# Second MLP's down projection by seven block products in place of eight

**Profile.** One profiled execution on the slowest core, in us unless ns is written; L12 is line 12 of the kernel. 1 busy time (PEld: TensorE's weight loads), 2 busy tenths in 40 slices (PEclk: granted clock), 3 DMA queues, 4 the chain that ended last, 5 costly groups with the idle time before them and its releaser, 6 DMA issues.

```text
span 1157.0 us, 13947 instructions
## 1 busy us (share of the span) xinstructions
PE 1136.5 (98%) x5336; PEld 935.8 (81%) x5336; DVE 623.1 (54%) x844; ACT 375.4 (32%) x583; POOL 75.1 (6%) x58
## 2 busy tenths in 40 slices
PE   8999999999999999999999998899999999999998
PEld 7788888888888888888888776678888888888887
DVE  5765654743643643655555578945643543543542
ACT  6221233321321321234332467734321221222221
POOL 0000012000000000012210221113000000000000
PEclk9999999999999999999999999999999999999999
DMA  7433333333333333333322301103333233233232
GB/s 182 92 96 109 91 92 109 91 94 106 91 94 107 90 92 108 90 93 99 102 91 73 109 2 37 37 26 100 96 108 110 73 110 109 73 109 109 74 97 84
DMA packets 196965, 105.77 MB, mean 91 GB/s; under 512 B 12592, under 2 KB 190768, under 8 KB 196912
## 3 DMA queue, kind: packets, MB, share of 16 engines
q1 hardware_dynamic: 195872, 105.03, 31.8%
q10 hardware_dynamic: 1040, 0.00, 0.0%
HBM read 102.93 MB, written 2.10 MB: 91 GB/s over the span
## 4 chain that ended last, share of the span: by engine, by line
PE 93%; DVE 3%; issue 1%; ACT 1%; DMA 1%; SPq 0%; ACTq 0%; DVEq 0%
PE ps L387 78%; PE ps L539 9%; PE ps L561 2%; DVE nmax L1172 1%; PE ps L622 1%; PE ps L600 1%; DMA kv<-in_x 1%; PE ps L612 0%; ACT w_hi L704 0%; DVE h L1208 0%; PE ps L581 0%; PE ps L515 0%; DVE rinv L1182 0%; PE ps L504 0%; PE ps L405 0%
## 5 line engine op out<-in xcount | busy, mean ns | idle before, releaser
L387 PE MATMUL ps<-h,w_hi 128*128 128x512 f32 x1664 | 514.7, 390 | 3.2 <-DVE w_lo L943 1.7
L387 PEld LDWEIGHTS ps<-h,w_hi 128*128 128x128 f32 x1664 | 310.6, 188 | 67.9 <-DVE h L1208 1.8
L387 PE MATMUL ps<-h,w_lo 128*128 128x512 f32 x832 | 323.9, 389 | 0.0
L387 PE MATMUL ps<-ah,w_hi 128*128 128x512 f32 x1024 | 315.9, 390 | 0.0
L704 ACT ACTIVATE w_hi<-w_raw 128x1024 fp32r<-128x1024 f32 x191 | 200.0, 1053 | 267.1 <-DMA w_raw<-in_w_up 110.6
L943 DVE TENSOR_TENSOR w_lo<-w_raw,w_hi 128x1024 fp32r<-128x1024 f32 x191 | 240.2, 1260 | 54.9 <-ACT w_hi L704 54.0
L387 PEld LDWEIGHTS ps<-ah,w_hi 128*128 128x128 f32 x1024 | 191.8, 188 | 39.6
L387 PE MATMUL ps<-ah,w_lo 128*128 128x512 f32 x512 | 199.3, 389 | 0.0
L387 PEld LDWEIGHTS ps<-h,w_lo 128*128 128x128 f32 x832 | 156.2, 188 | 32.8
L954 DVE TENSOR_TENSOR xT<-ps,xT 128x512 f32<-128x512 f32 x80 | 55.3, 691 | 205.3 <-PE ps L387 205.3
L783 ACT ACTIVATE ah<-work 128x512 fp32r<-128x512 f32 x64 | 40.5, 632 | 239.5 <-DVE work L1046 239.5
(11 more groups left out here) (108 smaller groups left out, 615.9 us busy)
## 6 DMA issues: line engine op xcount, KB each, us to landing
w_raw<-in_w_up SPq DMA_DIRECT2D x64, 512.0 KB, 4.1
w_raw<-in_w_down SPq DMA_DIRECT2D x64, 512.0 KB, 4.0
w_raw<-in_a_w_in SPq DMA_DIRECT2D x23, 512.0 KB, 3.9
w_raw<-in_w_kv SPq DMA_DIRECT2D x16, 512.0 KB, 3.6
w_raw<-in_a_w_out SPq DMA_DIRECT2D x8, 512.0 KB, 3.9
w_raw<-in_w_q SPq DMA_DIRECT2D x8, 512.0 KB, 3.4
w_raw<-in_w_o SPq DMA_DIRECT2D x8, 512.0 KB, 4.0
kv<-in_x SPq DMA_DIRECT2D x4, 512.0 KB, 6.9
```

Of the source, the lines that this page charges most:

```text
L387: last = nc.tensor.matmul(ps[:, bank, :], w[:, s, k * P:(k + 1) * P], src(half, k), start=(k == 0 and i == 0), stop=(k == KC - 1 and i == 2))
```

**Old kernel.**

| what | value |
|---|---|
| median of 3 runs | 1158.43 us (1158.41 to 1159.25) |
| profiled execution, its own time | 1159.51 us |
| its span in the trace | 1157.0 us |
| TensorE matmul (PE) busy | 1136.5 us, 98%, 5336 instructions |
| VectorE (DVE) busy | 623.1 us, 54% |
| ScalarE (ACT) busy | 375.4 us, 32% |
| HBM read, written | 102.93 MB, 2.10 MB; 91 GB/s over the span |
| chain that ended last, share of PE | 93% |

**Task.**

```python
D_MODEL, SEQ, D_FF = 1024, 512, 4096

def squared_relu_mlp(h, w_up, w_down):
    a = jax.nn.relu(h @ w_up)
    return (a * a) @ w_down

for l in range(2):
    x = x + mixer(rms_norm(x, ...))      # convolution, then attention
    x = x + squared_relu_mlp(rms_norm(x, mlp_norm[l]), w_up[l], w_down[l])
```

**Patch.** The hidden activations of a quarter and its down weights are each cut into two by two blocks (256 tokens by 512 features, 512 by 512 weights). Seven block products in the form of Strassen and Winograd take the place of eight. Their operands are blocks or sums of blocks: `t_sum` makes the sums of weights, `s_sum` the sums of activations (the squared activations of a quarter now lie in `xT`), and each operand is then split into high and remainder. A product is 2 token blocks x 4 chunks x 3 = 24 matmuls into a pair of banks; some products go on adding in the banks of an earlier one (`CHAIN`, `FRESH`). The tokens now stand on the partitions, and `add_product` adds the banks to the residual stream `x_tok`, which is transposed in the first quarter (`tokens_T`, four transposes behind each up unit, where `final` had them). The raw down weights of a quarter have a buffer of their own, `b_raw`, in the place of `ah`. The loop over the quarters is unrolled. Left out below are the up unit (24 matmuls as before), the rectifying and squaring, the loads of up weights, and the new semaphores. `hi` and `lo` split weight slab `e` of a quarter, of 22: 8 up and 14 down.

```diff
+PRODUCTS = 7
+PER_Q = 8 + 2 * PRODUCTS
+RA, RB, RC = (4, 5), (6, 7), (2, 3)
+CHAIN = (RA, RC, RA, RB, RA, RB, RA)
+FRESH = (True, True, False, True, False, False, False)
+C_PART = ((0, 0), (0, 0), (0, 1), (1, 1), (1, 1), (0, 1), (1, 0))
+def entry(q, e):
...
         h2 = sb("h2", [P, 2, KC, T], F32R)
-        ah = sb("ah", [P, 16, T], F32R)
+        with nc.sbuf_tensor("ah", [P, 16, T], F32R) as ah:
+            pass
...
         q_nrm = [work[:, (4 + i) * T:(5 + i) * T] for i in range(2)]
+        t_raw = kv[:, 8:16, :].rearrange("p (s a) c -> p s (a c)", a=2)
+        q11, q21, q12, q22 = [b_raw[:, 2 * i:2 * i + 2, :] for i in range(4)]
+        t1, t2 = t_raw[:, 0:2, :], t_raw[:, 2:4, :]
+        b_src = [q11, q21, t2, t1, q12, q22, q11]
+        a_11, a_12, a_21, a_22 = [xT[:, 4 * k:4 * k + 4, t * 256:(t + 1) * 256] for t, k in ((0, 0), (0, 1), (1, 0), (1, 1))]
+        s_1, s_2, s_3 = [work[:, (2 + 2 * i) * T:(4 + 2 * i) * T].rearrange("p (k t) -> p k t", t=256) for i in range(3)]
+        a_src = [a_11, a_12, s_2, s_1, s_3, s_1, a_22]
+        a_op = [[h2[:, half, 2 * b:2 * b + 2, :].rearrange("p a (k t) -> p (a k) t", t=256) for half in range(2)] for b in range(4)]
         v_all = kv[:, 8:16, :].rearrange("p a b -> p (a b)").rearrange("p (t f) -> p t f", t=TB)
         x_tok = kv[:, 0:8, :].rearrange("p a b -> p (a b)").rearrange("p (t f) -> p t f", t=TB)
...
@@ -308,11 +340,39 @@
                 load(S_Q + n, wq_d[:, 2 * kk:2 * kk + 2, g * T:(g + 1) * T])
             for m in range(KC):
                 load(S_WO + m, cols(wo_d, m))
-            mlp(1, S_MLP1)
-            for m in range(KC):
-                sp.wait_ge(s_fc, m + 1)
-                sp.dma_start(out_d[:, :, m * P:(m + 1) * P],
-                             kv[:, m, :].rearrange("p (t c) -> p t c", t=TB)).then_inc(s_out, 16)
...
+            def load_down(q, part):
+                if q:
+                    sp.wait_ge(s_wlo, entry(q - 1, (22, 12, 18, 20)[part]))
+                k0, n0 = q * KC + 4 * (part % 2), T * (part // 2)
+                for i in range(2):
+                    sp.dma_start(b_raw[:, 2 * part + i, :].rearrange("p (k c) -> p k c", k=2),
+                                 dn_d[1][:, k0 + 2 * i:k0 + 2 * i + 2, n0:n0 + T]).then_inc(s_b[part], 16)
+            for q in range(NQ):
+                load_up(q, 0)
+                load_up(q, 1)
+                if q == 0:
+                    sp.wait_ge(s_S, STEPS)
+                for part in (1, 2, 3, 0):
+                    load_down(q, part)
+                for j in range(2, 8):
+                    load_up(q, j)
+            for p, done in ((1, 0), (4, 1), (5, 2), (6, 3)):
+                half, nh = C_PART[p]
+                for tb in range(2):
+                    t = 2 * half + tb
+                    sp.wait_ge(s_dv, 14 * (NQ - 1) + 2 * p + tb + 1)
+                    sp.dma_start(out_d[:, t, nh * T:(nh + 1) * T], x_tok[:, t, nh * T:(nh + 1) * T]).then_inc(s_out, 16)
             sp.wait_ge(s_out, 16 * KC)
...
                                 range(KC), act_chunk if m == 0 else None).then_inc(s_used, 1)
-                        if last and layer == 1 and m >= 1:
-                            final(m - 1)
-                    if last and layer == 1:
-                        final(KC - 1)
...
+            def down_product(q, p):
+                pe.wait_ge(s_wlo, entry(q, 10 + 2 * p))
+                pe.wait_ge(s_xlo, PRODUCTS * q + p + 1)
+                op = a_op[(PRODUCTS * q + p) % 4]
+                done = 14 * q + 1
+                for tb in range(2):
+                    if p == 0 and q:
+                        pe.wait_ge(s_dv, done + tb - 2)
+                    elif p == 0:
+                        pe.wait_ge(s_fc, KC)
+                    elif p == 1:
+                        pe.wait_ge(s_up, 8 * q + 8)
+                    elif p == 3 and q:
+                        pe.wait_ge(s_dv, done + tb - 4)
+                    elif p == 3:
+                        pe.wait_ge(s_rB, 3)
+                    else:
+                        pe.wait_ge(s_dv, done + tb + (0, 0, 4, 6, 8)[p - 2])
+                    for k in range(4):
+                        s_ = entry(q, 8 + 2 * p + k // 2) % RING
+                        cols = slice((k % 2) * T, (k % 2 + 1) * T)
+                        for i, (half, w) in enumerate(((0, w_hi), (0, w_lo), (1, w_hi))):
+                            last = nc.tensor.matmul(ps[:, CHAIN[p][tb], :], op[half][:, k, tb * P:(tb + 1) * P], w[:, s_, cols],
+                                                    start=(FRESH[p] and k == 0 and i == 0), stop=(k == 3 and i == 2),
+                                                    skip_group_check=not FRESH[p])
+                    last.then_inc(s_dp, 1)
+            def mlp1():
+                for q in range(NQ):
+                    for j in range(8):
+                        up_unit(q, j)
+                        if q == 0:
+                            if j == 0:
+                                norm_sums(NORM_M1)
+                            if j == 1:
+                                norm_spread(NORM_M1)
+                            tokens_T(j)
+                    for p in range(PRODUCTS):
+                        down_product(q, p)
             mlp(0, S_MLP0, U_MLP0, I_M0, NORM_M0)
...
@@ -914,16 +1027,88 @@
             for n in WO_SPLITS[KC]:
                 split(S_WO + n)
-            def after1(m):
...
+            def ring_free(q, e):
+                e -= RING
+                if e < 0:
+                    q, e = q - 1, e + PER_Q
+                if q < 0:
+                    act.wait_ge(s_used, S_MLP1 + e - PER_Q + 1)
+                elif e < 8:
+                    act.wait_ge(s_used, S_MLP1 + 8 * q + e + 1)
+                else:
+                    act.wait_ge(s_dp, 14 * q + 2 * ((e - 8) // 2) + 2)
+            def hi(q, e):
+                src = raw_up(q, e) if e < 8 else raw_down(q, e)
+                ring_free(q, e)
+                nc.scalar.activation(w_hi[:, entry(q, e) % RING, :], src, ACT.Copy).then_inc(s_whi, 1)
...
+            def a_hi(q, p, ks=slice(0, 4)):
+                if PRODUCTS * q + p >= 4:
+                    act.wait_ge(s_dp, 2 * (PRODUCTS * q + p - 3))
+                if p in (2, 3, 4, 5):
+                    act.wait_ge(s_ssum, 5 * q + (4, 3, 1, 5)[p - 2])
+                else:
+                    act.wait_ge(s_asq, 8 * q + (4 if p == 0 else 8 if p == 6 else 4 + ks.stop))
+                nc.scalar.activation(a_op[(PRODUCTS * q + p) % 4][0][:, ks, :], a_src[p][:, ks, :], ACT.Copy).then_inc(s_xhi, 1)
+            for q in range(NQ):
+                for j in range(8):
+                    if j + 2 < 8:
+                        hi(q, j + 2)
+                    if q == 0 and j == 1:
+                        row_scales(3)
+                    if q == 0 and j:
+                        copy_x(j - 1)
+                    if j:
+                        squared(q, j - 1)
+                    if q == 0 and j == 7:
+                        copy_x(7)
+                    if j == 5:
+                        a_hi(q, 0)
+                    if j >= 5:
+                        hi(q, j + 3)
+                    if j == 7:
+                        a_hi(q, 1, slice(0, 2))
+                squared(q, 7)
+                hi(q, 11)
+                a_hi(q, 1, slice(2, 4))
+                a_hi(q, 2)
+                for p in range(1, PRODUCTS):
+                    if p < PRODUCTS - 1:
+                        hi(q, 10 + 2 * p)
+                        hi(q, 11 + 2 * p)
+                    elif q < NQ - 1:
+                        hi(q + 1, 0)
+                        hi(q + 1, 1)
+                    if p + 2 < PRODUCTS:
+                        a_hi(q, p + 2)
         @block.vector
@@ -1261,7 +1446,123 @@
                 chunk_lo(I_M1, m, g_m1)
             for n in WO_SPLITS[KC]:
                 split(S_WO + n)
-            mlp(1, S_MLP1, U_MLP1, NORM_M1, 3, lambda m: None)
+            def lo(q, e):
+                src = w_raw[:, (S_MLP1 + 8 * q + e) % RAW, :] if e < 8 else b_src[(e - 8) // 2][:, e % 2, :]
+                slot_ = entry(q, e) % RING
+                dve.wait_ge(s_whi, entry(q, e + 1))
+                V.tensor_tensor(w_lo[:, slot_, :], src, w_hi[:, slot_, :].bitcast(F32), ALU.subtract).then_inc(s_wlo, 1)
...
+            def t_sum(q, i, half):
+                n = 8 * q + 2 * i + half
+                if i == 0:
+                    dve.wait_ge(s_b[0], 32 * (q + 1))
+                    dve.wait_ge(s_b[2], 32 * (q + 1))
+                elif i == 1:
+                    dve.wait_ge(s_b[3], 32 * (q + 1))
+                    dve.wait_ge(s_tsum, 8 * q + half + 1)
+                elif i == 3:
+                    dve.wait_ge(s_b[1], 32 * (q + 1))
+                    dve.wait_ge(s_tsum, 8 * q + 2 + half + 1)
+                out_, x_, y_ = ((t1, q12, q11), (t2, q22, t1), (q12, q22, q12), (q11, q21, t2))[i]
```

(184 more changed lines are left out.)

**After the run.** About level: a run takes 0.35% less time than it did.

The changed kernel takes 1155.01 us (median of 10 runs, 1153.79 to 1157.45) beside 1159.38 us for the kernel before on the same chip: ratio 0.9965, 95% interval 0.9955 to 0.9975. It is faster by about 4 us, where the prediction said 11. The profiled execution has a span of 1153.0 us, 4.0 less than before.

A forecast was written before the change was run, and what follows sets the result against it. The prediction took TensorE to bound the kernel throughout the second MLP. It summed 1158.4 - 22.0 (down sets) - 1.3 (end) + 12 (stalls) to about 1147 us, range 1138 to 1157.

The forecast's parts named there:

- The matmuls saved: Second MLP: seven of eight down sets made, so four sets of 5.49 us leave the critical path, 22.0 us.
- VectorE's load: Down part of a quarter: some 35 us of VectorE work against 38.4 us of matmuls; fits on the whole, not everywhere.
- The first stall: After the last up unit, before VectorE adds product 0 and splits for product 2: a stall of nearly 2 us.
- The first quarter: Transposes that stood behind each down set move ahead into the first quarter and cost the same there.
- The second stall: Down part of each quarter, after the extra sum at product 3: a stall of 1 us or more.
- 3 us a quarter, 12 in all: Down parts of the second MLP: total stalls from VectorE's fixed order of work, added to the time.
- The end: End of the kernel: the last transposes and copy (0.67 and 0.60 us) go, about 1.3 us.
- The stated other side: Round trips delay VectorE about 1 us at each of seven products: 28 us of stalls, 1163 us; slower given 0.08.

**Why the prediction was right in its direction and wrong in its size.**

The main cause of the small gain: one long TensorE wait a quarter, 1.8 us ahead of the third of the seven products in three quarters and 2.85 us ahead of the second in the first, and a stretch of matmuls at half clock behind each. The waits come from the order in which VectorE, and in the first quarter ScalarE, take their work. With the smaller waits of the first quarter they cost about 17 of the 22 us that the missing matmuls saved. Shown for the order of VectorE's work: with VectorE's work in another order around the third product, and all of it still done, the changed kernel went from 1155.0 to 1142.35 us; its waits for weight remainders fell from 8.8 to 3.1 us and the half-clock stretches in the MLP from four to none.

- **The matmuls saved were right.** The prediction took off 22.0 us for four down sets. 5240 matmuls are left of 5336, and 96 at 0.227 us from start to start are 21.8 us.
- **VectorE's load was right.** Its passes measured 1.22 and 0.68 us, as taken, and in the down parts of the second and third quarters it was busy 33.4 us where 35 were forecast. That the work fits in total and not in each place was right too: the reordered kernel, with the same work, shows it.
- **The first stall was right in three quarters, in place and nearly in size.** "Nearly 2 us" ahead of the third product was forecast; it is 1.8 us in the last three quarters.
- **The first quarter was foreseen wrongly.** The transposes moved into it were to cost the same there. But ScalarE stands still for 4.80 us for the last of them before it splits the second product's weights, and TensorE then waits 0.8 us for the copy of the transposed residual stream, 2.85 us ahead of the second product and 0.5 us ahead of the third. That the copy makes the 2.85 us is read from the order of ScalarE's work; no run moved it.
- **The second stall, "1 us or more" after the extra sum, did not come.** In the changed kernel no wait stands ahead of the sixth product; in the reordered kernel, where TensorE gets there earlier, 0.23 to 0.51 us do in each quarter.
- **The step that failed: 3 us a quarter, 12 in all.** It priced a wait as its own length and put nothing down for the clock. Behind each long wait the granted clock fell (0.72 on average over 6 us) and matmuls of 512 columns started 0.43 us apart in place of 0.227; that is 1.5 to 1.7 us a time, some 6.6 us in four quarters. Waits for weight remainders (8.8), the wait for the copy (0.8), half clock (6.6) and the last matmul before a wait, which takes its recorded 0.39 us when none overlaps it (0.16 more, six times, 1.0) make 17. The waits by themselves, 10.6 of these, lie near the 12 only by luck: the forecast stall at the sixth product is missing from them and those of the first quarter were not forecast. Moving only the addition of the first product ahead of the remainder of the third product's activations shows the clock's part: three waits went from 1.8 to 0.6 us, 3.6 us in all, and the time fell by 10.3; of the 9.1 us between the two traces about 5 are half clock.
- **The end was right:** 1.3 us were to go, 1.6 went (3.2 us from the last matmul to the end in place of 4.8).
- **What is left:** 21.8 + 1.6 - 17 would be a gain of 6.4 us, and the two spans differ by 4.0. One more set of four transposes (0.4 us) runs among the matmuls, since the last set used to stand in the end part, and the MLP begins 0.6 us later (its first sums at 805.31 in place of 804.67). It begins later since matmuls of the attention ahead of it, at 724 to 728 us, ran at a granted clock of 0.59 (1.00 in the kernel before). That cost 1.2 us in a stretch that the change leaves alone, and why the clock fell there is open. About 1.4 us are not assigned.
- **The stated other side** (about 1 us lost at each of the seven products, 1163 us) did not happen: in the last three quarters the loss stands at one product, and in the first mostly at one.

The Trainium skill, "TensorE: Matmul & The Clock Gate", section "Wait — 56ns, not 53.3ns?", has matmuls of 512 columns start 426.7 ns apart when the array is cold, at 1.2 GHz. This case's rows agree: two matmuls from 950.40 to 951.25 us, 0.425 each. By the same section they start 215.7 ns apart at 2.4 GHz; here it is 0.227 us, and the measurement decides.

What stays open is what decides between two equal waits. In a kernel without the seven products, a pause of 2.08 us was followed by slow matmuls once in three, one of 3.28 us twice in three; of two traces of the changed kernel, one has them behind its wait of 2.85 us and the other not. No wait of 0.8 us or less in the MLP had them. In the attention ahead of the MLP a wait of 1.32 us, with shorter ones before it, was followed by the half clock in the changed kernel, and the same wait (1.33 us) in the kernel before was not; all four traces of kernels with the seven products have it there, and none of the three with eight.

**What to carry to other kernels.**

A product saved on TensorE is worth its matmuls only if the operands of the next ones stay ahead of it everywhere: follow the in-order queue of the engine that makes them through the tightest stretch, and put ready work into its waits for a partner engine. Follow the partner's queue too: in the first quarter ScalarE stood 4.80 us at one copy, with the next product's weights behind it. One pair of additions moved ahead was worth 10.3 us here. By these runs, price a TensorE wait of about 1.8 us or more as its length plus up to 1.7 us of half clock, and one of 0.8 us or less as its length; shortening a wait can then bring more than the time cut from it.

**What the runs showed of the hardware that was not expected.**

A wait of 1.8 us in a kernel whose TensorE is otherwise full can bring the clock down from 2.4 to 1.2 GHz, for 7 to 10 matmuls of 512 columns (0.425 us from start to start in place of 0.227) once TensorE has started again. It is not certain. In the MLP it came behind all seven waits of 1.79 to 1.91 us, behind one of three of 2.08, three of four of 2.85 and two of three of 3.28, and not behind single ones of 1.64 and 1.73 us; waits of 2.08 and of 3.28 us were followed by it and not followed by it in one execution. Single runs of the changed kernel lie 3.7 us apart (1153.79 to 1157.45), those of the kernel with VectorE's work reordered, which has no such wait in the later quarters, 1 us (1142.17 to 1143.12).
